# Four raw weight buffers, from the eighth projection tile on, in a hybrid decoder step

## The chip, the cores and the metric

The kernel runs as one program on the eight cores of one Trainium2 chip. A core has TensorE (PE, matmuls, with the loading of their weights shown as PEld), VectorE (DVE), ScalarE (ACT), GpSimd (POOL) and SyncE (SP), which issues most transfers; 16 DMA engines move the data. The metric is the time on the device in microseconds (us) of the slowest core. The clock that TensorE was granted is given as a share of its full 2.4 GHz; its other level is 1.2 GHz.

## What is computed

One layer of a decoder: a normalised and modulated input is projected, four groups of heads work on parts of the projection, and a second projection brings the result back.

```python
def _pre(x, c, norm_g, w_ada, b_ada, w_in):
    mod = jnp.einsum("nd,de->ne", jax.nn.silu(c), w_ada) + b_ada
    shift, scale, gate = jnp.split(mod[:, None, :], 3, axis=-1)
    h = _rmsnorm(x, norm_g) * (1.0 + scale) + shift
    z = jnp.einsum("nld,de->nle", h, w_in)
    return _split_proj(z), gate
...
def _post(x, gate, branches, gate_paths, w_out):
    y = jnp.concatenate([b.astype(x.dtype) * jax.nn.silu(gp)
                         for b, gp in zip(branches, gate_paths)], axis=-1)
    return x + gate * jnp.einsum("nle,ed->nld", y, w_out)
```

The branches are pooling over 2 to 16 tokens, dilated attention in windows (6 heads, dilations 1, 4 and 16), a gated convolution over 3 tokens, and window attention (4 heads). There are 2048 prompt tokens and 8 samples with caches; the width is 1024 and everything is float32.

## The kernel before

A core has 256 tokens of the prompt and one sample, with the neighbouring tokens that its windows reach. Matmuls keep float32 precision by splitting both operands into a high and a low part and adding three products (`three`, lines 661 to 663: high by high, low by high, high by low).

**Setup** (to about 117 us): the modulation, the normalised tokens `h_hi` and `h_lo` (transposed, columns are tokens, in a part a of 640 columns and a part b), and the values v, which go out to DRAM.

**Projections** (about 117 to 281 us): 26 tiles of 128 output columns, in the order `PROJ`: dk0 dq0 dk1 dq1 dk2 dq2 sk0 sq0 sq1 pu0 pg0 pu1 pg1 ch0 dg0 ch1 cg0 cc0 and so on. Tiles are counted from 0 here: tile 4 is dk2, the last of the dilated keys, tile 7 is sq0, the eighth. Only the dk tiles read part a of h. A tile takes one to four groups of 24 matmuls (sk, pu, ch and cc two, dk four, the others one); group n fills PSUM bank n % 2, so it waits until group n - 2 was evacuated (`emptied`).

The weights of a tile pass three steps. SP loads 512 KB into a raw buffer (`raw_load`, line 522 for these tiles); ScalarE casts that to the high part (`raw_high`, line 1043), VectorE subtracts for the low part (`raw_low`, line 1299). The numbering is r = tile + 4, because the four loads of the value weights come first; after tile 25 come the nine of `w_out`. There are two raw buffers, `w_raw[r % 2]`: load r waits until the subtraction of r - 2 is done (`split_done`). High and low parts have three buffers, so cast and subtraction of tile t wait for the matmuls of tile t - 3.

In the loop over tiles, ScalarE and VectorE take the cast and the subtraction of tile t + 2 first and evacuate tile t after them:

```python
for t in range(NT):
    if 0 < t < NT - 2:
        raw_high(4 + t + 2)
    for n in of_tile[t]:
        if by_act(n):
            evac(n)
```

VectorE has the same with `raw_low`, then `shift_column(t)`, which writes the bias `zb` that each evacuation of tile t waits for, on ScalarE too. An engine carries out its instructions in order.

GpSimd waits for the last dk tile and then loads v back from DRAM into the place of h's part a (line 602, 3.6 MB); when that has landed it stores keys and values to the outputs (line 629).

**Attention and output** (from about 281 us): logits go to three buffers `lg`, of which `lg[0]` and `lg[1]` lie in the place of h's part a too; the first is written by VectorE in `slot(0)`, in the loop's iteration for tile 23. Then the second projection, with `w_out` cast in the same way, and the final norm.

Of the kernel before, what the change touches and what calls it, by code (L numbers as in the profile page):

```python
# [20 lines left out]
P = 128  # L21
D = 1024
# [11 lines left out]
Y = 9  # L34
# [23 lines left out]
NT = len(PROJ)  # L58
# [79 lines left out]
def build_program(nc, a):  # L138

    with ExitStack() as ctx:  # L140
# [17 lines left out]
        def sem(name):  # L158
            return ctx.enter_context(nc.semaphore(name))
# [6 lines left out]
        gate_bc = keep.put("gate_bc", [P, D])  # L166
# [83 lines left out]
        v16 = av.put("v16", [P, 8, 384])  # L250
        svt_at = av.at
        svt = av.put("svt", [P, 6, P])
        lg = [av.put(f"lg{b}", [P, 1024]) for b in range(2)]
        lg.append(Plan(lg2_at).put("lg2", [P, 1024]))
        p_t.append(Plan(lg2_at + 4096).put("p_t2", [P, D]))
        gate_r = av.put("gate_r", [P, P])
# [41 lines left out]
        small_loaded = sem("small_loaded")  # L298
        ada_loaded = [sem(f"ada_loaded{b}") for b in range(2)]
        x_loaded = [sem(f"x_loaded{b}") for b in range(4)]  # L300
        raw_loaded = [sem(f"raw_loaded{b}") for b in range(2)]
        zeroed = sem("zeroed")
        c_ready = sem("c_ready")
        strip_half = sem("strip_half")
# [118 lines left out]
        def last_tile(*names):  # L423
            return tiles_of(*names)[-1]

        RAWS = 4 + NT + Y


        class Unit:
# [68 lines left out]
        @block.sync  # L498
        def _(sp):
            def ada_load(n):  # L500
                j, r = ADA_ORDER[n // 2], n % 2
                if n >= 2:
                    sp.wait_ge(strip_half, n - 1)
                sp.dma_start(ada[n % 2][:], wv[:, 4 * r:4 * r + 4, 512 * j:512 * j + 512]).then_inc(ada_loaded[n % 2], 16)

            def x_load(i):
                c0, rows = TILES[TILE_ORDER[i]]
                if i >= 4:
                    sp.wait_ge(xt_done, i - 3)
                sp.dma_start(x_in[i % 4][0:rows, :], a["x_rows"][c0:c0 + rows, :]).then_inc(x_loaded[i % 4], 16)  # L510

            def raw_load(r):
                if 2 <= r < 4 + NT + 2:
                    split_done(sp, r - 2)
                if r - 2 >= 4 + NT:
                    sp.wait_ge(row_mm, r - 2 - 4 - NT + 1)
                    sp.wait_ge(wo_scaled, r - 2 - 4 - NT + 1)
                if r < 4:
                    sp.dma_start(w_raw[r % 2][:].rearrange("p (k c) -> p k c", k=2), a["w_v"][:, 2 * r:2 * r + 2, :]).then_inc(
                        raw_loaded[r % 2], 16)  # L520
                elif r < 4 + NT:
                    sp.dma_start(w_raw[r % 2][:], a["w_tiles"][r - 4]).then_inc(raw_loaded[r % 2], 16)
                else:
                    sp.dma_start(w_raw[r % 2][:], a["w_out"][r - 4 - NT]).then_inc(raw_loaded[r % 2], 16)

            sp.dma_start(c_sb[:], a["c_t"]).then_inc(c_loaded, 16)
            ada_load(0)
            ada_load(1)
            sp.wait_ge(zeroed, 2)
            sp.dma_start(mod[0:2, :], a["b_ada"]).then_inc(mod_loaded, 16)  # L530
            sp.dma_start(consts[:, 0:C_EARLY], a["const"][:, 0:C_EARLY]).then_inc(const_loaded, 16)
            raw_load(0)
            raw_load(1)
            ada_load(2)
            sp.dma_start(g_bc[:], a["norm_g"]).then_inc(mod_loaded, 16)
            x_load(0)
            ada_load(3)
            raw_load(2)
            raw_load(3)
            for i in range(1, 6):  # L540
                x_load(i)

            for what, n in ((ada_load, 4), (ada_load, 5), (x_load, 6), (x_load, 7), (ada_load, 6), (ada_load, 7), (x_load, 8),
                            (x_load, 9), (ada_load, 8), (ada_load, 9), (x_load, 10), (ada_load, 10), (ada_load, 11)):
                what(n)
            for r in range(4, 6):
                raw_load(r)
            for name, t in (("pool_scale", pool_scale), ("conv_w", conv_w), ("state_u", state_u),
                            ("state_z", state_z), ("neg_sink", neg_sink)):
                sp.dma_start(t[:], a[name]).then_inc(small_loaded, 16)  # L550
            sp.dma_start(sink_col[SWA_ROW:SWA_ROW + NHS, :], a["sink_col"]).then_inc(small_loaded, 16)
            sp.dma_start(consts[:, C_EARLY:], a["const"][:, C_EARLY:]).then_inc(late_loaded, 16)
            sp.dma_start(a["pool_s"][0:14, :], a["pool_rows"][1:15, :]).then_inc(out_stored, 16)
            sp.dma_start(a["conv_s"][0:1, :], a["conv_rows"][1:2, :]).then_inc(out_stored, 16)
            for r in range(6, RAWS):
                raw_load(r)

            sp.wait_ge(pv_done, PDIL)
            sp.dma_start(x_own[:], a["x_rows"][OWN0:SAME, :].rearrange("(b q) d -> q b d", q=P)).then_inc(end_loaded, 16)
            sp.dma_start(final_g[:], a["final_g"]).then_inc(end_loaded, 16)  # L560
            sp.dma_start(x_s[:], a["x_rows"][SAMPLE0:SAMPLE0 + 1, :]).then_inc(end_loaded, 16)
            sp.wait_ge(y_ready, 1)
            sp.dma_start(a["y_sample"], r_s[:]).then_inc(out_stored, 16)
            sp.wait_ge(y_ready, 2)
            sp.dma_start(a["y_prompt"][0:P, :], resid[:, 0, :]).then_inc(out_stored, 16)
            sp.wait_ge(y_ready, 3)
            sp.dma_start(a["y_prompt"][P:OWN, :], resid[:, 1, :]).then_inc(out_stored, 16)
            sp.wait_ge(out_stored, 16 * 5)
            sp.wait_ge(columns_stored, 16 * 7)
            sp.wait_ge(own_stored, 16)  # L570

        @block.gpsimd
        def _(pool):
# [11 lines left out]
            for r in range(2, 4):  # L585
                pool.wait_ge(raw_hi, r + 1)
                k = slice(2 * r, 2 * r + 2)
                nc.gpsimd.tensor_tensor(wv_lo[:, k, :], w_raw[r % 2][:].rearrange("p (k c) -> p k c", k=2),
                                        wv_hi[:, k, :].bitcast(F32), ALU.subtract).then_inc(wv_split, 1)
            for i in range(11):  # L590
                v_store(i)
# [67 lines left out]
        def _(pe):  # L659
# [208 lines left out]
            def sample_row_parts(j):  # L868

                for k in range(Y):  # L870
                    if scale_slot(k) != j:
                        continue
                    r = 4 + NT + k
                    pe.wait_ge(raw_loaded[r % 2], 16 * (r // 2 + 1))
                    if k == 0:
                        pe.wait_ge(ys_ready, 1)
                    for c in range(4):
                        m = pe.matmul(psum[32 * c:32 * c + 32, 7, 0:256], y_t[:, k, OWN:OWN + 1].broadcast_to([P, 32]),  # L878
                                      w_raw[r % 2][:, 256 * c:256 * c + 256], start=(k == 0), stop=(k == Y - 1))
                    m.then_inc(row_mm, 1)  # L880

            def decode(s):
# [119 lines left out]
        def _(act):  # L1002
# [15 lines left out]

            def raw_high(r):

                act.wait_ge(raw_loaded[r % 2], 16 * (r // 2 + 1))
                raw = w_raw[r % 2][:]
                if r < 4:
                    dst, raw = wv_hi[:, 2 * r:2 * r + 2, :], raw.rearrange("p (k c) -> p k c", k=2)
                elif r < 4 + NT:
                    t = r - 4
                    if t < 2:
                        act.wait_ge(strip_half, 12)
                    elif t == 2:
                        act.wait_ge(row_done, 6)  # L1030
                    else:
                        tile_done(act, t - 3)
                    dst, raw = w_hi[t % 3][:], raw.rearrange("p (k c) -> p k c", k=KD)
                else:
                    k = r - 4 - NT
                    if k == 0:
                        tile_done(act, NT - 1)
                    if k == 7:
                        branches_done(act)
                        act.wait_ge(columns_stored, 16 * 7)  # L1040
                    act.wait_ge(wo_scaled, k + 1)
                    dst, raw = wo_hi[k][:], wo[k][:]
                nc.scalar.copy(dst, raw).then_inc(raw_hi, 1)  # L1043
# [174 lines left out]
        def _(dve):  # L1218
# [61 lines left out]
            def raw_low(r):  # L1280

                dve.wait_ge(raw_hi, r + 1)
                raw = w_raw[r % 2][:]
                if r < 2:
                    k = slice(2 * r, 2 * r + 2)
                    dst, hi, raw = wv_lo[:, k, :], wv_hi[:, k, :], raw.rearrange("p (k c) -> p k c", k=2)
# [14 lines left out]
            def scale_out(k):  # L1301

                r = 4 + NT + k
                dve.wait_ge(raw_loaded[r % 2], 16 * (r // 2 + 1))
                if k == 0:
                    tile_done(dve, NT - 1)
                if k == 7:
                    dve.wait_ge(columns_stored, 16 * 7)
                dve.tensor_tensor(wo[k][:], w_raw[r % 2][:], gate_bc[:], ALU.mult).then_inc(wo_scaled, 1)

            dve.memset(c_silu[:], 0.0).then_inc(zeroed, 1)
            dve.memset(mod[:], 0.0).then_inc(zeroed, 1)
# [477 lines left out]
```

## Time and profile before

| | |
|---|---|
| Median of 3 runs | 387.19 us (383.46 to 389.87) |
| The profiled execution | 386.78 us |
| Span of its slowest core, core 3 | 385.0 us |
| Spans of the eight cores | 372.5 to 385.0 us |
| Mean granted clock of the cores | 0.960 to 0.981 |

The span is from the first to the last instruction of a core; the time on the device is what the execution took in all. The profile below is that of core 3 where no other is named.

### The profile page before, as it was taken

The page shows a single profiled execution, that of the slowest core. Times are in us where ns is not written, and L with a number is a line of the kernel's source. Part 1 is how long each engine was busy: PE and PEld are TensorE (multiplying, and loading weights), DVE is VectorE, ACT ScalarE, POOL GpSimd, SP SyncE. Part 2 cuts the span into 40 slices and gives each one's busy share as a digit, 9 for nine tenths or more (in the row PEclk, how much of TensorE's full clock was granted, in tenths as well). Part 3 has the DMA queues.
Part 4 walks back from the last instruction along what each step waited for, and adds up shares of the span by engine and source line. Part 5 has one row for each costly group of instructions (what it writes and reads, how often), then busy time and mean ns, then how long its engine had stood idle before and what let it go on. Part 6 is the DMA issues. An engine that isn't in the chain of part 4 may idle for free.

```text
span 385.0 us, 6001 instructions; the slowest of 8 cores (372.5 to 385.0 us)
## 1 busy us (share of the span) xinstructions
PE 334.9 (87%) x2484; PEld 275.2 (71%) x2484; DVE 168.7 (44%) x308; ACT 141.1 (37%) x249; POOL 32.8 (9%) x47
## 2 busy tenths in 40 slices
PE   1254989999999999999986998998989999889793
PEld 0003968686669899999976897967967778556582
DVE  3145534643130141312233844463446888952432
ACT  1235644322230042223341426221545868750321
POOL 0004000000010020016060000010000000200000
PEclk9997899999999999999998999996999999999698
DMA  7996797916941051309959452853103212600002
GB/s 199 289 296 212 196 298 233 318 43 206 344 148 77 2 198 54 111 0 242 344 64 168 132 172 63 108 104 113 54 2 114 109 57 80 238 2 0 0 2 109
DMA packets 18372, 52.93 MB, mean 137 GB/s; under 512 B 2711, under 2 KB 3000, under 8 KB 18214
## 3 DMA queue, kind: packets, MB, share of 16 engines
q1 hardware_dynamic: 15544, 43.88, 39.2%
q0 software_dynamic: 2800, 8.65, 7.0%
q8 instruction: 20, 0.33, 0.4%
q14 instruction: 8, 0.07, 0.1%
HBM read 47.97 MB, written 4.57 MB: 136 GB/s over the span
## 4 chain that ended last, share of the span: by engine, by line
PE 74%; DMA 15%; DVE 4%; ACT 3%; issue 2%; SPq 0%; DVEq 0%; ACTq 0%
PE psum L661 17%; PE psum L662 16%; PE psum L663 16%; DMA ada<-w_ada 5%; PE psum L808 5%; PE psum L865 5%; DMA w_raw<-w_tiles 5%; PE psum L822 4%; DMA g_bc<-norm_g 3%; DMA x_in<-x_rows 2%; PE psum L678 2%; PE psum L707 2%; PE psum L694 1%; DVE w_lo L1299 1%; PE psum L878 1%
## 5 line engine op out<-in xcount | busy, mean ns | idle before, releaser
L661 PE MATMUL psum<-h_hi_b,w_hi 128*128 128x260 f32 (+3 forms) x288 | 87.1, 302 | 6.9 <-DVE z_u L1389 3.4
L662 PE MATMUL psum<-h_lo_b,w_hi 128*128 128x260 f32 (+3 forms) x288 | 86.2, 299 | 0.0
L663 PE MATMUL psum<-h_hi_b,w_lo 128*128 128x260 f32 (+3 forms) x288 | 86.0, 298 | 0.0
L661 PEld LDWEIGHTS psum<-h_hi_b,w_hi 128*128 128x128 f32 x288 | 56.1, 195 | 9.1 <-DVE w_lo L1299 5.6
L663 PEld LDWEIGHTS psum<-h_hi_b,w_lo 128*128 128x128 f32 x288 | 56.2, 195 | 0.0
L662 PEld LDWEIGHTS psum<-h_lo_b,w_hi 128*128 128x128 f32 x288 | 56.1, 195 | 0.0
L1299 DVE TENSOR_TENSOR w_lo<-w_raw,w_hi 128x1024 fp32r<-128x1024 f32 x26 | 31.7, 1224 | 51.7 <-ACT w_hi L1043 47.3
L1043 ACT CAST w_hi<-w_raw 128x1024 fp32r<-128x1024 f32 x26 | 27.2, 1049 | 34.6 <-DMA w_raw<-w_tiles 21.1
L678 PE MATMUL psum<-ada,c_silu 128*32 128x512 f32 x96 | 14.8, 715 | 11.7 <-DMA ada<-w_ada 11.7
L1008 ACT ACTIVATE gate_bc<-x_in 128x1024 f32<-128x1024 f32 (+1 forms) x11 | 11.6, 1059 | 26.5 <-DMA x_in<-x_rows 26.5
L1127 ACT ACTIVATE lg<-lg,stats 128x1024 f32<-128x1024 f32 (+1 forms) x20 | 19.1, 954 | 4.6 <-DVE stats L1468 4.6
L661 PE MATMUL psum<-wv_hi,h_hi_b 128*128 128x512 f32 (+1 forms) x48 | 20.1, 419 | 0.0
L662 PE MATMUL psum<-wv_lo,h_hi_b 128*128 128x512 f32 (+1 forms) x48 | 18.9, 395 | 0.0
L663 PE MATMUL psum<-wv_hi,h_lo_b 128*128 128x512 f32 (+1 forms) x48 | 18.8, 393 | 0.0
L822 PE MATMUL psum<-consts,lg 128*128 128x128 f32 (+1 forms) x128 | 18.3, 281 | 0.4 <-ACT p_t L1140 0.4
L1142 ACT COPY p_t<-psum 128x1024 f32<-128x1024 f32 x12 | 12.1, 1011 | 13.7 <-PE psum L822 13.7
L707 PE MATMUL psum<-consts,x_in 128*128 128x128 f32 (+1 forms) x88 | 12.0, 282 | 5.5 <-DVE x_in L1265 5.5
L678 PEld LDWEIGHTS psum<-ada,c_silu 128*32 128x32 f32 x96 | 2.4, 117 | 20.0 <-issue 11.8
L1468 DVE CUSTOM_DVE_ANT_0 lg<-psum,consts 128x1024 f32<-128x1024 f32 x12 | 14.2, 1220 | 5.0 <-PE psum L808 5.0
L808 PE MATMUL psum<-kd,q 64*32 64x128 f32 (+4 forms) x216 | 15.2, 364 | 1.0 <-DVE stats L1468 0.9
L1232 DVE TENSOR_TENSOR mod<-mod,psum 128x512 f32<-128x512 f32 x6 | 4.1, 689 | 26.8 <-PE psum L678 24.0
L822 PEld LDWEIGHTS psum<-consts,lg 128*128 128x128 f32 (+1 forms) x128 | 13.5, 139 | 3.2 <-issue 2.8
(232 smaller groups left out, 590.7 us busy)
## 6 DMA issues: line engine op xcount, KB each, us to landing
w_raw<-w_tiles SPq DMA_DIRECT2D x26, 512.0 KB, 5.0
ada<-w_ada SPq DMA_DIRECT2D x12, 1024.0 KB, 9.9
x_in<-x_rows SPq DMA_DIRECT2D x10, 512.0 KB, 8.9
w_raw<-w_out SPq DMA_DIRECT2D x9, 512.0 KB, 3.8
w_raw<-w_v SPq DMA_DIRECT2D x4, 512.0 KB, 10.3
consts<-const SPq DMA_DIRECT2D x1, 1947.0 KB, 12.9
v<-v_dram POOLq DMA_DIRECT2D x4, 384.0 KB, 8.0
v<-v_dram POOLq DMA_DIRECT2D x1, 1536.0 KB, 14.5
```

Source lines behind the costliest of these rows:

```text
L661: pe.matmul(out, hi, mhi, start=start, stop=False)
L662: pe.matmul(out, hi, mlo, start=False, stop=False)
L663: return pe.matmul(out, lo, mhi, start=False, stop=stop)
L678: m = pe.matmul(psum[32 * c:32 * c + 32, b, :], c_silu[:, 4 * r + c, :], ada[n % 2][:, c, :], start=(r == 0), stop=(r == 1))
L707: m = pe.transpose(dst[:, k, :], x_in[i % 4][0:rows, k * P:k * P + P], ident[0:rows, 0:rows])
L808: m = pe.matmul(psum[r0:r1, b, at:at + k_.shape[-1]], q_, k_, start=True, stop=True)
L822: m = pe.transpose(psum[0:w, 4 + x // 512, x % 512:x % 512 + P], lg[s % 3][:, x:x + w], ident)
L865: m = pe.matmul(o, v, pt, start=(x == 0), stop=(x == last))
L1043: nc.scalar.copy(dst, raw).then_inc(raw_hi, 1)
L1127: nc.scalar.activation(lg[s % 3][:, 0:u.width], lg[s % 3][:, 0:u.width], ACT.Exp, scale=-1.0, bias=stats[:, c:c + 1], accum_out=stats[:, c ...
L1299: dve.tensor_tensor(dst, raw, hi.bitcast(F32), ALU.subtract).then_inc(raw_split, 1)
L1468: dve.tensor_tensor_reduce(out=lg[s % 3][:, 0:u.width], in0=src, in1=u.off, scale=u.slope, scalar=neg_sink[:, u.head:u.head + 1] if u.swa ...
```

## The change

Two more raw buffers, `w_raw[2]` and `w_raw[3]`, are laid over `lg[0]` and `lg[1]`. From r = `RAW_WIDE` = 11 (tile 7) to the last projection tile the loads go round four buffers, beginning with the new ones; before and after that they go round the first two. `raw_buf(r)` names the buffer, `raw_turn(r)` how often it was filled by then, `raw_before(r)` the load that filled it before. Load 11 also waits until the matmuls of tile 4 are done, since the new buffers lie in h's part a.

```diff
+        lg_at = av.at
         lg = [av.put(f"lg{b}", [P, 1024]) for b in range(2)]
+        w_raw += [Plan(lg_at + 4096 * b).put(f"w_raw{2 + b}", [P, D]) for b in range(2)]
...
-        raw_loaded = [sem(f"raw_loaded{b}") for b in range(2)]
+        raw_loaded = [sem(f"raw_loaded{b}") for b in range(4)]
...
         RAWS = 4 + NT + Y
+        RAW_WIDE = 4 + last_tile("dk") + 3
+
+        def raw_buf(r):
+
+            if r < RAW_WIDE:
+                return r % 2
+            if r < 4 + NT:
+                return (r - RAW_WIDE + 2) % 4
+            return (r - 4 - NT) % 2
+
+        def raw_turn(r):
+
+            return sum(raw_buf(x) == raw_buf(r) for x in range(0, r + 1))
+
+        def raw_before(r):
+
+            return max([x for x in range(r) if raw_buf(x) == raw_buf(r)], default=-1)
...
             def raw_load(r):
-                if 2 <= r < 4 + NT + 2:
-                    split_done(sp, r - 2)
-                if r - 2 >= 4 + NT:
-                    sp.wait_ge(row_mm, r - 2 - 4 - NT + 1)
-                    sp.wait_ge(wo_scaled, r - 2 - 4 - NT + 1)
+                before = raw_before(r)
+                if 0 <= before < 4 + NT:
+                    split_done(sp, before)
+                if r == RAW_WIDE:
+                    tile_done(sp, last_tile("dk"))
+                if before >= 4 + NT:
+                    sp.wait_ge(row_mm, before - 4 - NT + 1)
+                    sp.wait_ge(wo_scaled, before - 4 - NT + 1)
...
                 elif r < 4 + NT:
-                    sp.dma_start(w_raw[r % 2][:], a["w_tiles"][r - 4]).then_inc(raw_loaded[r % 2], 16)
+                    sp.dma_start(w_raw[raw_buf(r)][:], a["w_tiles"][r - 4]).then_inc(raw_loaded[raw_buf(r)], 16)
...
             def raw_high(r):
 
-                act.wait_ge(raw_loaded[r % 2], 16 * (r // 2 + 1))
-                raw = w_raw[r % 2][:]
+                act.wait_ge(raw_loaded[raw_buf(r)], 16 * raw_turn(r))
+                raw = w_raw[raw_buf(r)][:]
```

The other readers of the raw buffers (`raw_low`, `scale_out`, `sample_row_parts` and GpSimd's subtraction) change in the same way, from `r % 2` and `r // 2 + 1` to `raw_buf(r)` and `raw_turn(r)`.

SP's queue has the loads in the same order before and now. Before, they alternate between buffers 0 and 1, and each waits for `raw_split`, which each subtraction counts up. Now, from the load of tile 7 to that of tile 12; the number behind `w_raw` is the buffer's, in brackets stands the semaphore that a load waits for, and `group_done` is counted up by each group of matmuls:

```order
L544 DMA w_raw2_117<-w_tiles 128x1024 [waits group_done]
L544 DMA w_raw3_118<-w_tiles 128x1024
L544 DMA w_raw0_64<-w_tiles 128x1024 [waits raw_split]
L544 DMA w_raw1_65<-w_tiles 128x1024 [waits raw_split]
L544 DMA w_raw2_117<-w_tiles 128x1024 [waits raw_split]
L544 DMA w_raw3_118<-w_tiles 128x1024 [waits raw_split]
```

No load changed its place in the queue; that of tile 7 now waits for a group of matmuls, that of tile 8 for nothing more, and those of tiles 9 to 12 for the subtractions of tiles 6, 5, 7 and 8.

ScalarE, before, from the cast of tile 7 to that of tile 9, with the evacuations of tiles 5 (`q`) and 6 (`sk`) between them; `raw_loaded` is the landing of a load:

```order
L1043 CAST w_hi1_67<-w_raw1_65 128x1024 [waits group_done,raw_loaded1]
L1086 ACTIVATE q_87<-psum,zb_52,consts_49 128x32x4x2 [waits zb_ready,group_done]
L1084 ACTIVATE q_87<-psum,consts_49 128x2
L1043 CAST w_hi2_99<-w_raw0_64 128x1024 [waits group_done,raw_loaded0]
L1086 ACTIVATE sk_92<-psum,zb_52 128x30 [waits zb_ready,group_done]
L1082 COPY sk_92<-psum 128x3
L1086 ACTIVATE sk_92<-psum,zb_52 128x320
L1043 CAST w_hi0_66<-w_raw1_65 128x1024 [waits group_done,raw_loaded1]
```

And now:

```order
L1065 CAST w_hi1_67<-w_raw2_117 128x1024 [waits group_done,raw_loaded2]
L1108 ACTIVATE q_87<-psum,zb_52,consts_49 128x32x4x2 [waits zb_ready,group_done]
L1106 ACTIVATE q_87<-psum,consts_49 128x2
L1065 CAST w_hi2_99<-w_raw3_118 128x1024 [waits group_done,raw_loaded3]
L1108 ACTIVATE sk_92<-psum,zb_52 128x30 [waits zb_ready,group_done]
L1104 COPY sk_92<-psum 128x3
L1108 ACTIVATE sk_92<-psum,zb_52 128x320
L1065 CAST w_hi0_66<-w_raw0_64 128x1024 [waits group_done,raw_loaded0]
```

No instruction moved on ScalarE; the casts read other buffers and wait for the landings there, each still ahead of the evacuation of the tile two before it.

## Rows read from the trace of the kernel before

**Rows 1.** The page: busy time by engine, then the last chain's shares by line.
```profile
PE 334.9 (87%) x2484; PEld 275.2 (71%) x2484; DVE 168.7 (44%) x308; ACT 141.1 (37%) x249; POOL 32.8 (9%) x47
...
PE psum L661 17%; PE psum L662 16%; PE psum L663 16%; DMA ada<-w_ada 5%; PE psum L808 5%; PE psum L865 5%; DMA w_raw<-w_tiles 5%; PE psum L822 4%; DMA g_bc<-norm_g 3%; DMA x_in<-x_rows 2%; PE psum L678 2%; PE psum L707 2%; PE psum L694 1%; 
```

**Rows 2.** The page's groups: busy us, mean ns of one, idle before, its releaser.
```profile
L1043 ACT CAST w_hi<-w_raw 128x1024 fp32r<-128x1024 f32 x26 | 27.2, 1049 | 34.6 <-DMA w_raw<-w_tiles 21.1
```

**Rows 3.** Chain in order of time, core 3, 181 to 208 us: start, us, what.
```profile
184.30 7.75 DMA w_raw<-w_tiles
...
192.07 1.06 ACT w_hi L1043
...
194.41 10.05 DMA w_raw<-w_tiles
...
206.96 0.49 DVE z_u L1387
...
207.67 0.36 PE psum L661
```

**Rows 4.** 182 to 224 us, cores 0, 3, 5, 6, 7: PE, PEld, DVE, ACT, POOL busy, clock, DMA.
```profile
182.00:224.00 42.00, 37.75 (x292) 35.59 (x291) 19.80 (x43) 14.11 (x25) 6.85 (x8) 0.96 0.66 185
...
182.00:224.00 42.00, 36.77 (x285) 34.71 (x284) 17.80 (x40) 13.31 (x22) 6.92 (x8) 0.96 0.71 180
...
182.00:224.00 42.00, 35.05 (x268) 32.69 (x267) 18.59 (x39) 13.54 (x22) 6.85 (x8) 0.96 0.77 171
...
182.00:224.00 42.00, 38.17 (x296) 35.91 (x295) 19.99 (x46) 13.01 (x22) 5.92 (x8) 0.96 0.80 146
...
182.00:224.00 42.00, 35.04 (x267) 32.60 (x265) 16.61 (x38) 13.72 (x22) 6.43 (x7) 0.96 0.75 175
```

**Rows 5.** The same view, core 3, two shorter stretches.
```profile
181.70:187.30 5.60, 5.60 (x48) 5.60 (x48) 2.05 (x4) 2.05 (x4) 0.00 (x0) 1.00 0.99 358
207.60:212.30 4.70, 4.63 (x26) 4.67 (x27) 1.04 (x4) 0.39 (x1) 0.00 (x0) 0.64 0.84 125
```

**Rows 6.** Cores: span in us, mean granted clock.
```profile
core 0: 384.2 us, clock 0.965
...
core 3: 385.0 us, clock 0.965
...
core 5: 384.6 us, clock 0.970
core 6: 379.7 us, clock 0.960
core 7: 384.0 us, clock 0.973
```

**Rows 7.** Loads issued at 155.7, 173.8, 177.2 (us to landing); queues, 182 to 192.
```profile
w_raw<-w_tiles SPq DMA_DIRECT2D x1, 512.0 KB, 3.9
...
w_raw<-w_tiles SPq DMA_DIRECT2D x1, 512.0 KB, 7.7
...
w_raw<-w_tiles SPq DMA_DIRECT2D x1, 512.0 KB, 9.8
...
q0 software_dynamic: 694, 2.26, 63.7%
q1 hardware_dynamic: 321, 1.18, 35.1%
```

**Rows 8.** Timeline, core 3: GpSimd, ScalarE, VectorE, ScalarE, TensorE; start, us.
```profile
171.59 0.72 POOL L602 DMA_DIRECT2D v<-v_dram  x1 [33.93 <-PE psum L663]
...
171.03 0.53 ACT L1086 ACTIVATE kd<-psum,zb 128x320 f32<-128x320 f32 x1 [6.49 <-PE psum L663]
...
172.52 1.23 DVE L1299 TENSOR_TENSOR w_lo<-w_raw,w_hi 128x1024 fp32r<-128x1024 f32 x1 [4.47 <-ACT w_hi L1043]
...
174.18 0.81 ACT L1086 ACTIVATE q<-psum,zb,consts 128x256 f32<-128x256 f32 x1 [1.69 <-DVE zb L1349]
...
177.63 0.32 PE L661 MATMUL psum<-h_hi_b,w_hi 128*128 128x354 f32 x1
```

More of the change, by code:

```diff
@@ L512, in raw_load @@
             def raw_load(r):
-                if 2 <= r < 4 + NT + 2:
-                    split_done(sp, r - 2)
-                if r - 2 >= 4 + NT:
-                    sp.wait_ge(row_mm, r - 2 - 4 - NT + 1)
-                    sp.wait_ge(wo_scaled, r - 2 - 4 - NT + 1)
+                before = raw_before(r)
[6 more added lines that the diff above has]
+                    sp.wait_ge(wo_scaled, before - 4 - NT + 1)
                 if r < 4:
-                    sp.dma_start(w_raw[r % 2][:].rearrange("p (k c) -> p k c", k=2), a["w_v"][:, 2 * r:2 * r + 2, :]).then_inc(
-                        raw_loaded[r % 2], 16)
+                    sp.dma_start(w_raw[raw_buf(r)][:].rearrange("p (k c) -> p k c", k=2), a["w_v"][:, 2 * r:2 * r + 2, :]).then_inc(
+                        raw_loaded[raw_buf(r)], 16)
                 elif r < 4 + NT:
-                    sp.dma_start(w_raw[r % 2][:], a["w_tiles"][r - 4]).then_inc(raw_loaded[r % 2], 16)
+                    sp.dma_start(w_raw[raw_buf(r)][:], a["w_tiles"][r - 4]).then_inc(raw_loaded[raw_buf(r)], 16)
                 else:
-                    sp.dma_start(w_raw[r % 2][:], a["w_out"][r - 4 - NT]).then_inc(raw_loaded[r % 2], 16)
+                    sp.dma_start(w_raw[raw_buf(r)][:], a["w_out"][r - 4 - NT]).then_inc(raw_loaded[raw_buf(r)], 16)
             sp.dma_start(c_sb[:], a["c_t"]).then_inc(c_loaded, 16)
@@ L587, in _ @@
                 k = slice(2 * r, 2 * r + 2)
-                nc.gpsimd.tensor_tensor(wv_lo[:, k, :], w_raw[r % 2][:].rearrange("p (k c) -> p k c", k=2),
+                nc.gpsimd.tensor_tensor(wv_lo[:, k, :], w_raw[raw_buf(r)][:].rearrange("p (k c) -> p k c", k=2),
                                         wv_hi[:, k, :].bitcast(F32), ALU.subtract).then_inc(wv_split, 1)
@@ L873, in sample_row_parts @@
                     r = 4 + NT + k
-                    pe.wait_ge(raw_loaded[r % 2], 16 * (r // 2 + 1))
+                    pe.wait_ge(raw_loaded[raw_buf(r)], 16 * raw_turn(r))
                     if k == 0:
@@ L878, in sample_row_parts @@
                         m = pe.matmul(psum[32 * c:32 * c + 32, 7, 0:256], y_t[:, k, OWN:OWN + 1].broadcast_to([P, 32]),
-                                      w_raw[r % 2][:, 256 * c:256 * c + 256], start=(k == 0), stop=(k == Y - 1))
+                                      w_raw[raw_buf(r)][:, 256 * c:256 * c + 256], start=(k == 0), stop=(k == Y - 1))
                     m.then_inc(row_mm, 1)
@@ L1282, in raw_low @@
                 dve.wait_ge(raw_hi, r + 1)
-                raw = w_raw[r % 2][:]
+                raw = w_raw[raw_buf(r)][:]
                 if r < 2:
@@ L1303, in scale_out @@
                 r = 4 + NT + k
-                dve.wait_ge(raw_loaded[r % 2], 16 * (r // 2 + 1))
+                dve.wait_ge(raw_loaded[raw_buf(r)], 16 * raw_turn(r))
                 if k == 0:
@@ L1308, in scale_out @@
                     dve.wait_ge(columns_stored, 16 * 7)
-                dve.tensor_tensor(wo[k][:], w_raw[r % 2][:], gate_bc[:], ALU.mult).then_inc(wo_scaled, 1)
+                dve.tensor_tensor(wo[k][:], w_raw[raw_buf(r)][:], gate_bc[:], ALU.mult).then_inc(wo_scaled, 1)
             dve.memset(c_silu[:], 0.0).then_inc(zeroed, 1)
```

## The prediction

> **What bounds the kernel now.** I read the page first. TensorE is busy for 87% of the span, and projection matmuls (L661 to L663) hold the larger part of the chain that ended last; but the chain by line also has 5% of `DMA w_raw<-w_tiles`, weights coming in [rows 1]. The group of the cast (L1043) says the same from the other side: ScalarE stands idle 34.6 us before its 26 casts, 21.1 of them until such a load lands [rows 2]. The chain in order of time shows where: from 184 to 208 us it runs load, cast, load, cast, then an evacuation on VectorE, then the matmul at 207.67 that had waited for it [rows 3]. So TensorE doesn't wait for weights as such. Its group n needs the PSUM bank that group n-2 filled; the evacuation of tile t stands on ScalarE and VectorE behind the cast and the subtraction for tile t+2; and that cast waits for its load. A late load of tile t+2 holds the bank of tile t.
>
> The price is read per core, since the slowest ends the run. In the 42 us from 182 to 224, TensorE is idle 42.00 - 37.75 = 4.25 us on core 0, 5.23 on core 3, 6.95 on core 5, 3.83 on core 6 and 6.96 on core 7, and the mean granted clock is 0.96 on all five [rows 4]. Of its levels of 2.4 and 1.2 GHz, a mean of 0.96 is 8% of 42 us at the lower, 3.4 us, which do the work of 1.7: another 1.7 us lost. The row of core 3 from 207.60 to 212.30 is such a place: one tile's 24 matmuls take 4.6 us at 0.64, just after the wait of 3.4, where two such tiles take 5.6 at 1.00 [rows 5]. Losses: 5.9 us (core 0), 6.9 (core 3), 8.7 (5), 5.5 (6), 8.7 (7). Taken from the spans [rows 6], these leave 378.3, 378.1, 375.9, 374.2 and 375.3. What lies outside the span is 386.78 - 385.0 = 1.8 us.
>
> **Removed: the waits from tile 9 on.** A load into one of two buffers can't be issued before the subtraction two tiles back; that put the loads of tiles 9 to 14 beside GpSimd's reloads of v (from 171.6 [rows 8]) and its later stores; those of tiles 9 and 10 took 7.7 and 9.8 us against 3.9 in a quiet stretch [rows 7], and the two in the chain 7.75 and 10.05 [rows 3]. With four buffers the load of tile t waits for tile t-4, so from tile 11 on each is issued some two tiles earlier, about 6 us of TensorE work (two tiles of one group: 5.6 us [rows 5]), and I expect the waits of rows 4 from tile 12 on to go whole. What is late next there is nothing that a row shows: cast t waits for tile t-3 to be done, which TensorE sets itself.
>
> **Added: a later start of tiles 7 and 8.** The new buffers lie where h's low part is read by the dk projections, so the load of tile 7 waits for the last dk tile, done at 171.0 (the evacuation that waited for the same matmul starts at 171.03 [rows 8]). Before, this load had long landed. On SP's queue stand behind it the loads of tiles 8, 9 and 10, which now go out within about 1 us of it: 9 and 10 some 2 and 5 us earlier than before (173.8 and 177.2), 7 some 15 us later (155.7) and 8 by a little less. The wait on ScalarE for tile 7 holds the evacuation of tile 5, for tile 8 that of tile 6.
>
> From landing to a free bank is 3.6 us: cast 1.05 [rows 2], subtraction 1.23, and from its end at 173.75 to the end of the evacuation at 175.0 another 1.25 [rows 8], with 0.1 between. TensorE wants tile 6's second group at 177.63 [rows 8], tile 7 at 181.7, tile 9 at 187.3 [rows 5], its second group about 190.2, tile 10 about 193.2. So the loads of tiles 7 to 11 must land by 174.0, 178.1, 183.7, 186.6 and 189.6, each later by what TensorE has lost till then.
>
> The first load goes out at 171.1, just before GpSimd's reloads, so I give it the quiet 3.9: 175.0, a stall of 1.0. (Zero would need a landing 2.9 after the issue.) The spacing of those behind it isn't shown, since no trace has four in a queue. Upper bound: the load issued at 177.23 was queued behind that of 173.78 and landed at 187.0, 5.5 us after it [rows 7]. Lower bound: both queues moved 3.44 MB in the 10 us from 182, so an even half gives 512 KB in 3.0 us [rows 7]. At 3.0 only the first stall is left: 1.0 in all. At 5.5 the landings are 175.0, 180.5, 186.0, 191.5 and 197.0, and the stalls 1.0 + 1.4 + 0 + 2.5 + 2.5 = 7.4. I take the middle, 4.3, since the queue now stays full, while before the load of tile 11 was issued only at 184.3 [rows 3], late in its predecessor's flight: 175.0, 179.3, 183.6, 187.9, 192.2, stalls 1.0 + 0.2 + 0 + 0.1 + 1.3 = 2.6 us.
>
> On the share, the row has SP's queue (q1) with 321 packets against 694 of GpSimd's (q0) [rows 7], a third. The Trainium skill's page "DMA: Bandwidth & Descriptors", section "Queues, rings and completion order", says that each DMA engine takes turns between the queues that have work, packet by packet. By that rule two full queues would share evenly, so the spacing would be 3.0 and the sum 1.6 us lower than mine; with the third that the row has it would be near 5 and the sum higher. The row is of a queue that was not full all the time, so no run here decides it yet.
>
> **What costs nothing.** No engine gets an instruction more or in another place; only buffer names and the waits of SP's loads change. GpSimd's reloads of v get two loads more beside them (1 MB, 3 us at 344 GB/s), but TensorE reads none of it before the decode's values at tile 19. The load of w_out 0 waits for tile 25's subtraction where it waited for tile 24's; its first readers wait for the last projection anyway, which has tile 25's own 24 matmuls and the tile's before them still to come; without that cover it would cost a load, 3.9. lg's buffers are first written in the iteration that follows their last weights, by the engine that read them.
>
> **The sum.** Core 0: 384.2 - 5.9 + 2.6 = 380.9; core 3: 385.0 - 6.9 + 2.6 = 380.7; core 5: 378.5; core 6: 376.8; core 7: 377.9. Slowest 380.9, with 1.8 outside 382.7. The profiled execution (386.78) stands 0.4 below the median shown (387.19), so I say 382.5, 1.2% under the median.
>
> **Rivals.**
> - *The loads share the engines badly and give it back.* With a spacing of 5.5 the stalls are 7.4, two of them above 2 us; a wait of 3.4 was followed by a lower clock [rows 5], so 1.6 more could come: core 0 at 384.2 - 5.9 + 7.4 = 385.7 up to 387.3, a time of 387.5 to 389. For it: the row of 9.8 us. Against: GpSimd's reloads run out by 193, so the last stalls shrink; with those at half it is 385 to 387. Chance 0.2.
> - *Slower: the first load doesn't land first.* If the four loads of one burst progress together instead of one after the other, tile 7's lands when nearly all 2 MB are in, with about as much of GpSimd's beside it: 4 MB at 344 GB/s is 12 us, so 184 to 185. Tile 6's second group then waits to 188, 10 to 11 us, with 1.6 to 3 for the clock: core 0 at 378.3 + 13 = 391, a time of 393. It decides from a landing later than about 180, where new losses exceed the 5.9 removed. Against: of the loads of 173.78 and 177.23 the first landed 5.5 before the second [rows 7]. Chance 0.06.
> - *All of it is won.* If the first load lands by 174 and the spacing is near 3, core 0 ends at 378.3 to 379.3: 380 to 381, lower still if the shorter run spares a fall of the clock further on. Chance 0.2.
> - *It does not do what it says*: the waits stay because the casts wait for tiles and not for loads. The 21.1 us of [rows 2] speak against it; this would give 386 to 388 and lies within the first rival's chance.
>
> **How the numbers follow.** The forecast case, 381 to 385, has 0.54. The range runs from 377.5 (all won, clock included) to 389 (first rival), and leaves out the slower one and little else. Two per cent, about what a measurement of this kernel can tell from no change, is 7.7 us: faster than 379.4 needs all won and more, 0.16; slower than 394.9 needs the slower rival at its worst, 0.04; the rest, 0.80, is within.
>
> **What would show it.** Right: from tile 11 on casts start when TensorE frees their weight buffer, not when a load lands; the 1.8 and 3.4 us waits are gone; TensorE's idle time from 182 to 224 falls under 3 us on every core; a wait of 0.5 to 2 us at tile 6's second group and little at tile 7; loads of tiles 8 to 11 landing 3 to 5.5 us apart. Wrong: a wait above 3 us at tile 6 or 7, a first landing after 177, waits at tiles 12 to 15 as long as before, or a slowest core that lost its time outside 171 to 224 us.

## The result, and the profile after

The changed kernel takes 383.14 us (median of 20 runs, 381.36 at the least) beside 387.64 us for the kernel before (20 runs, 383.46 at the least). The ratio is 0.9915, 95% interval 0.9890 to 0.9941: faster, by less than the 2% that counts as a difference here. The medians, here and below, count every execution; the ratios leave out those in a slower state, such as the 408.48 and 415.49 us of the change, in which four cores had mean clocks of 0.82 to 0.85. The forecast was 382.5 us. The profiled execution took 383.7 us, and its slowest core is core 1.

On the page, the chain by line has 1% left of the weights coming in, where it had 5% [rows 1]. The cast's group (now L1065) stands idle 27.9 us, most of that until TensorE frees a weight buffer; before it was 34.6, most of it until a load landed [rows 2].

```profile
PE 337.0 (88%) x2484; PEld 275.7 (72%) x2484; DVE 169.7 (44%) x308; ACT 140.8 (37%) x249; POOL 31.7 (8%) x47
...
PE psum L683 18%; PE psum L684 17%; PE psum L685 17%; DMA ada<-w_ada 9%; PE psum L830 5%; PE psum L887 5%; PE psum L844 4%; PE psum L700 3%; PE psum L729 2%; PE psum L716 1%; DMA w_raw<-w_tiles 1%; PE psum L900 1%; PE psum L709 1%; PE psum L856 1%; DVE x_in L1287 1%
...
L1065 ACT CAST w_hi<-w_raw 128x1024 fp32r<-128x1024 f32 x26 | 27.1, 1047 | 27.9 <-PE psum L685 14.7
```

The stretch of [rows 4], 182 to 224 us, on cores 0 to 7 in order (stretch, its length, busy time of PE, PEld, DVE, ACT and POOL, clock, DMA share, GB/s):

```profile
182.00:224.00 42.00, 42.00 (x328) 40.35 (x327) 23.45 (x50) 14.64 (x25) 6.22 (x8) 0.92 0.84 201
...
182.00:224.00 42.00, 42.00 (x327) 40.35 (x326) 22.11 (x49) 14.92 (x26) 5.91 (x8) 0.92 0.85 205
...
182.00:224.00 42.00, 42.00 (x326) 40.33 (x326) 19.99 (x46) 15.70 (x29) 6.96 (x8) 0.90 0.83 176
...
182.00:224.00 42.00, 42.00 (x321) 40.35 (x320) 21.03 (x49) 15.42 (x28) 6.10 (x8) 0.90 0.86 213
...
182.00:224.00 42.00, 42.00 (x313) 40.35 (x312) 20.28 (x45) 14.81 (x28) 5.91 (x8) 0.89 0.88 222
...
182.00:224.00 42.00, 42.00 (x330) 39.95 (x329) 20.04 (x46) 16.15 (x30) 5.90 (x8) 0.93 0.72 190
...
182.00:224.00 42.00, 42.00 (x332) 40.35 (x331) 22.27 (x50) 14.65 (x25) 5.96 (x8) 0.93 0.87 226
...
182.00:224.00 42.00, 42.00 (x331) 40.35 (x331) 20.01 (x46) 16.34 (x30) 5.91 (x8) 0.93 0.83 199
```

TensorE does not wait at all: 42.00 of 42.00 us on every core, where 3.8 to 7.0 us were missing on the five cores of [rows 4]. But it is not at full speed: the mean clock is 0.89 to 0.93, lower than the 0.96 that it had with the waits. Four stretches of core 1: inside the part at the lower clock, behind it, and two near the end, in the second projection:

```profile
193.00:200.00 7.00, 7.00 (x54) 7.00 (x53) 1.88 (x3) 2.45 (x4) 0.00 (x0) 0.81 1.00 320
214.00:221.00 7.00, 7.00 (x57) 5.35 (x56) 4.83 (x11) 1.75 (x4) 0.54 (x1) 1.00 0.85 74
...
366.00:371.20 5.20, 5.20 (x24) 4.23 (x23) 3.26 (x6) 2.44 (x7) 0.00 (x0) 1.00 0.01 3
371.20:374.00 2.80, 2.80 (x13) 2.31 (x12) 0.24 (x1) 0.00 (x0) 0.00 (x0) 0.81 0.46 187
```

0.81 is neither of the levels that the trace of before has (1.00 and 0.5; the 0.64 of [rows 5] is a mean of these). It is granted on all eight cores, from 188 to 197 us on, for 15 to 22 us, and the two cores of each of the pairs 0 and 1, 2 and 3, 4 and 5, 6 and 7 have it for the same time (17.7, 22.3, 15.2 and 15.2 us). Cores 0 and 1 have it once more from 371 us, for 7 us, in a part that the change leaves alone; the DMA share just before was 0.01.

The one new wait is at tile 6's second group. The chain of core 1 in order of time (start, us, what):

```profile
171.17 4.69 DMA w_raw<-w_tiles
...
175.89 1.06 ACT w_hi L1065
...
178.11 0.16 DVE zb L1371
...
178.94 0.23 ACT q L1106
...
179.22 0.43 PE psum L683
```

Tile 7's load holds the cast, this the subtraction and the bias, these the evacuation of tile 5, and that the bank which TensorE wants: 1.28 us of waiting at 179.22. On cores 0 to 7 the wait is 1.13, 1.28, 0, 1.43, 1.94, 0, 1.34 and 0 us; core 4 then ran 3.4 us at half clock. No wait is left at tiles 7 to 16. The spans, beside those of [rows 6]:

```profile
core 0: 381.6 us, clock 0.957
core 1: 381.8 us, clock 0.966
core 2: 372.8 us, clock 0.971
core 3: 380.0 us, clock 0.967
core 4: 379.8 us, clock 0.966
core 5: 373.1 us, clock 0.970
core 6: 378.2 us, clock 0.966
core 7: 372.8 us, clock 0.970
```

From the first matmul of tile 9 to that of tile 17, the slowest core took 45.18 us before (core 3) and 39.63 now (core 1): 5.55 us won. From tile 5 to tile 9 it took 16.48 and now 18.01: 1.53 given back. Up to tile 5 and behind tile 17 the two cores differ by 0.8 more, and the spans by 3.2.

Loads now: time from issue to landing of tile 7's load on cores 1, 4 and 5, of tile 9's and of tile 11's on core 1; then both queues of core 1 from 176 to 190 us, when both are full (packets, MB, share of the engines), beside [rows 7].

```profile
w_raw<-w_tiles SPq DMA_DIRECT2D x1, 512.0 KB, 4.7
...
w_raw<-w_tiles SPq DMA_DIRECT2D x1, 512.0 KB, 5.4
...
w_raw<-w_tiles SPq DMA_DIRECT2D x1, 512.0 KB, 3.3
...
w_raw<-w_tiles SPq DMA_DIRECT2D x1, 512.0 KB, 8.8
...
w_raw<-w_tiles SPq DMA_DIRECT2D x1, 512.0 KB, 11.0
...
q0 software_dynamic: 567, 1.91, 52.3%
q1 hardware_dynamic: 561, 2.05, 45.1%
```

A load of tiles 7 to 16 takes up to 12.8 us now (before, up to 14.7), and from tile 8 on that costs nothing, since it is issued early enough. On core 1 those of tiles 7 to 13 land from 175.87 to 195.79, 3.3 us apart in the mean; on the eight cores it is 3.2 to 3.5.

### The profile page after: what moved, and what is told of

The parts are those of the page before. It is cut to its first block, busy times and chain, and to the rows that moved or that the text cites. A ratio compares the mean times of both kernels' runs of the same rounds, so it can differ in the third digit from the quotient of the medians.

```text
span 381.8 us, 6001 instructions; the slowest of 8 cores (372.8 to 381.8 us)
## 1 busy us (share of the span) xinstructions
PE 337.0 (88%) x2484; PEld 275.7 (72%) x2484; DVE 169.7 (44%) x308; ACT 140.8 (37%) x249; POOL 31.7 (8%) x47
## 4 chain that ended last, share of the span: by engine, by line
PE 80%; DMA 11%; DVE 3%; issue 2%; ACT 2%; SPq 0%; DVEq 0%; ACTq 0%
PE psum L683 18%; PE psum L684 17%; PE psum L685 17%; DMA ada<-w_ada 9%; PE psum L830 5%; PE psum L887 5%; PE psum L844 4%; PE psum L700 3%; PE psum L729 2%; PE psum L716 1%; DMA w_raw<-w_tiles 1%; PE psum L900 1%; PE psum L709 1%; PE psum L856 1%; DVE x_in L1287 1%
## 5 line engine op out<-in xcount | busy, mean ns | idle before, releaser
L1065 ACT CAST w_hi<-w_raw 128x1024 fp32r<-128x1024 f32 x26 | 27.1, 1047 | 27.9 <-PE psum L685 14.7
L700 PE MATMUL psum<-ada,c_silu 128*32 128x512 f32 x96 | 15.6, 753 | 13.0 <-DMA ada<-w_ada 13.0
L844 PE MATMUL psum<-consts,lg 128*128 128x128 f32 (+1 forms) x128 | 18.3, 281 | 0.4 <-ACT p_t L1162 0.4
L830 PE MATMUL psum<-kd,q 64*32 64x128 f32 (+4 forms) x216 | 15.2, 365 | 1.0 <-DVE stats L1490 0.9
L683 PE MATMUL psum<-wo_hi,y_hi 128*128 128x512 f32 x36 | 15.5, 431 | 0.5 <-DVE y_lo L1580 0.5
```

Of the source, the lines that this page charges most:

```text
L683: pe.matmul(out, hi, mhi, start=start, stop=False)
L700: m = pe.matmul(psum[32 * c:32 * c + 32, b, :], c_silu[:, 4 * r + c, :], ada[n % 2][:, c, :], start=(r == 0), stop=(r == 1))
L830: m = pe.matmul(psum[r0:r1, b, at:at + k_.shape[-1]], q_, k_, start=True, stop=True)
L844: m = pe.transpose(psum[0:w, 4 + x // 512, x % 512:x % 512 + P], lg[s % 3][:, x:x + w], ident)
```

## The experiments

Two theories stood for what the change doesn't win: **T1**, tile 7's load, which now waits for tile 4's last matmul, gives back 1 to 2 us at tile 6's second group; **T2**, the clock of 0.81, which could be the price of a TensorE that no longer stops. A third was open on the gain: **T3**, whether it takes four buffers at all, or only fewer reloads of v beside the loads. Three sets of runs, each on one chip: the first four kernels, the next four, the last three. Each ratio is to the kernel before, run in the same set. "Tiles 9 to 17" means from the first matmul of tile 9 to that of tile 17.

**1. Four buffers from tile 9 on.** Tiles 7 and 8 are loaded early again, as before the change. The last tile's load goes to buffer 0, since its turn would be buffer 2, where logits stand by then.

```diff
-        RAW_WIDE = 4 + last_tile("dk") + 3
+        RAW_WIDE = 4 + last_tile("dk") + 5
...
+            if r == 4 + NT - 1:
+                return 0
```

> Four buffers from tile 9 on instead of tile 7, so the loads of tiles 7 and 8 go into the first two buffers early, as before the change. If the wait of 1.1 to 1.9 us at tile 6's second group is the price of the late load of tile 7, it goes on every core and the time falls by 1 to 1.5 us against the change (about 382). If instead the time is set by the lower clock of 0.81 that follows from TensorE working without a pause, the wait goes but 0.81 starts as early or earlier and takes half of it back: 382.5 to 383.

Measured: 379.6 us, ratio 0.98 (0.9735 to 0.9866). There is no wait at tile 6 on any core, tiles 5 to 9 take 16.48 us as before the change, and tiles 9 to 17 take 37.88 to 38.45 with the clock at 1.00: no 0.81 either.

**2. The reload of v after tile 13**, all else as in the change.

```diff
-            tile_done(pool, last_tile("dk"))
+            tile_done(pool, PROJ.index(("ch", 0)))
```

> The change, with GpSimd's reload of v held back until the matmuls of tile 13 are done (it was the last dk tile, 4). Theory 1, the clock of 0.81 comes from unbroken TensorE work beside busy DMA engines: with the DMA engines half idle from 175 to 210 the clock stays at 1.00 there, tiles 9 to 13 take 6.05 and 3.04 us again, and the time falls by 1.5 to 3 us against the change (380 to 381.5); 0.81 may come behind 212 instead. Theory 2, it comes from unbroken TensorE work alone: 0.81 from about 190 to 210 as in the change, time 382 to 383. In both the load of tile 7 lands about 4 us after its issue instead of 4.5 to 5.

Measured: 403.93 us, ratio 1.0276 (1.0138 to 1.0413), a clear miss. Cores 0 and 1 of the profiled execution had a clock of 0.81 from 138 us on, for 117 us, so cores 2 to 7 are read for the rest. That stretch begins before tile 4, so before the four buffers and without the reload. Cores 0 and 2, 140 to 165 us, the same work at two clocks:

```profile
140.00:165.00 25.00, 24.13 (x144) 23.82 (x143) 5.97 (x11) 5.14 (x9) 0.00 (x0) 0.81 0.14 47
...
140.00:165.00 25.00, 24.12 (x160) 23.82 (x159) 5.97 (x11) 5.68 (x10) 0.00 (x0) 1.00 0.18 65
```

The new wait is in a place that I had not costed. Waits of core 2 from 240 to 270 us (who, for what: us in total, times, longest):

```profile
PE psum L932 <- DMA dec_kv<-dec_v: 15.9, 1, 15.9
```

GpSimd's queue on the same core (start, us, engine, line; in brackets the idle time before it and what ended that):

```profile
215.56 4.81 POOL L624 DMA_DIRECT2D v<-v_dram  x7 [78.42 <-PE psum L685]
...
235.92 1.64 POOL L645 TENSOR_TENSOR svt<-svt,vb 128x640 f32<-128x640 f32 x1 [12.10 <-DMA dec_vn<-v_dram]
...
241.68 0.85 POOL L663 DMA_DIRECT2D dec_kv<-dec_v  x1
```

Behind the reload on GpSimd stand the addition of the value bias, the stores, and the load of the decode's values, which TensorE waits for in the decode. Tiles 17 to 22 took 40 to 49 us instead of 31. The run still tells two things. From tile 9 to tile 17 cores 2 to 7 took 37.88 us: without the reload beside them nothing is late. And the load of tile 7 on core 2 took as long as in the change, though no reload ran:

```profile
w_raw<-w_tiles SPq DMA_DIRECT2D x1, 512.0 KB, 5.2
```

The loads behind it landed 2.3 and then 1.3 us apart there, against 3.3 beside the reload.

**3. Two buffers, the reload spread** over tiles 4 to 12 (T3).

```diff
+            tile_done(pool, 5)
             v_load(v1[:, 3:5, :], dil[OWN0:SAME]
...
+                tile_done(pool, 6 + e)
                 v_load(v4[:, e], dil[512
...
+            for f in range(0, 8, 2):
+                tile_done(pool, 8 + f // 2)
+                v_load(v16[:, f:f + 2, :], dil[0:SAME].rearrange("(q f) c -> q f c", f=8)[:, f:f + 2, :])
+            tile_done(pool, 12)
```

> The kernel before (two raw buffers), with GpSimd's reload of v spread over tiles 4 to 12, one piece of 128 to 384 KB per tile, instead of all at tile 4. If the buffers are what removes the waits, two of them still leave each load two tiles from its use: waits of 2 us or more in sum between 182 and 224 stay, and the time is 385 to 387. Rival: the waits came from the burst of the reload alone and the buffers were not needed: waits under 1 us, time 381 to 383, as with the change.

Measured: 386.76 us, ratio 1.0018 (0.9977 to 1.0059). Tiles 9 to 17 take 37.88 us on all eight cores, as with four buffers, so the waits of before do come from the reload in front of the loads. The time is lost behind them: tiles 17 to 22 take 31 to 42 us. Waits of core 0 from 222 to 245 us:

```profile
ACT w_hi L1048 <- DMA w_raw<-w_tiles: 9.9, 1, 9.9
...
PE psum L666 <- DVE z_c L1390: 9.2, 1, 9.2
```

GpSimd's stores and its load of the decode's values come later too, and with two buffers a load stands beside them: that of tile 19 took 19.8 us on core 0, from 216.1 to 235.9, while theirs went out from 212.1 and landed up to 235.7. The wait has moved; it isn't gone.

**4. A pause of TensorE** ahead of tile 9, by two fills on VectorE that TensorE waits for (T2).

```diff
+                if t == 8:
+                    dve.memset(sum_a[:], 0.0)
+                    dve.memset(sum_b[:], 0.0).then_inc(paused, 1)
...
+                if t == 9:
+                    pe.wait_ge(paused, 1)
```

> The change, with one pause put into TensorE ahead of tile 9 (it waits for two short fills on VectorE, about 1.5 us at 189). Theory 2, unbroken TensorE work alone brings 0.81: the pause puts it off or prevents it, and the 1.5 us paid come back, time within 0.5 us of the change. Theory 1, the DMA engines bring it: 0.81 starts at 188 to 193 as before and the time is 1 to 2 us above the change.

Measured: 383.58 us, ratio 0.9912 (0.9873 to 0.9950). No core has 0.81, but the kernels of 1 and 3 had none in the same set without a pause, so it decides nothing on T2. It does price a pause: 1.6 us ahead of tile 9 on every core. Tiles 5 to 9 take 18.3 to 22.3 us, with the wait at tile 6.

**5. The change once more, unaltered** (T2).

> The changed kernel, unaltered, on the chip that ran the experiments before it. If the granted clock of 0.81 belongs to the change, it is here again: tiles 9 to 16 take 39.4 to 40.1 us from start to start on every core instead of 37.9, the mean granted clock of the cores is about 0.966, and the time is about 383. If it was a thing of the other chip or of that one run, tiles 9 to 16 take 37.9 us, the clock is 0.974 to 0.977 and the time about 381.5.

Measured, on another chip than 1 to 4: 382.08 us, ratio 0.9866 (0.9749 to 0.9983). No core has 0.81, tiles 9 to 17 take 37.88 to 37.97 us, and the mean clock over its executions is 0.977, where the first set of the change had 0.966. The wait at tile 6 is here as in the first profile: 1.21 to 1.87 us on cores 0, 2, 4 and 7, at most 0.18 on the others.

**6. Two buffers, the reload spread early** (T3): parts after tiles 5, 6, 6, 7 and 8, so that it is over sooner.

```diff
+                if e == 1:
+                    tile_done(pool, 5)
                 v_load(v4[:, e], dil[512
...
+            for f, t in ((0, 6), (2, 6), (4, 7), (6, 8)):
+                tile_done(pool, t)
+                v_load(v16[:, f:f + 2, :], dil[0:SAME].rearrange("(q f) c -> q f c", f=8)[:, f:f + 2, :])
```

> Two raw buffers as before the change; GpSimd's reload of v cut up: its first parts after tile 4 as before, three quarters of v4 after tile 5, v16 in four pieces after tiles 6, 6, 7 and 8, the small ones behind it. Theory A (the late loads came from the reload standing in front of them, and the earlier spread lost its gain only because its last pieces landed late): no wait at tiles 9 to 16, 37.9 us for these, 31 us from tile 17 to tile 22 instead of the 31 to 42 of the spread before it, 379 to 381 us. Theory B (two buffers are too few): tiles 9 to 16 take 40 us or more, 385 to 388 us.

Measured: 383.70 us, ratio 0.9943 (0.9892 to 0.9993), between the two theories. Tiles 17 to 22 take 30 to 31 us again, but tiles 9 to 17 take 38.8 to 44.8. TensorE's waits on core 1 from 190 to 226 us:

```profile
PE psum L665 <- ACT z_u L1086: 2.6, 1, 2.6
PE psum L665 <- ACT z_c L1086: 2.4, 1, 2.4
```

**7. Four buffers from tile 9 on, and two loads more** in front of tile 9's (T2, by the bytes).

```diff
                     tile_done(sp, last_tile("dk"))
+                    for b in range(2):
+                        sp.dma_start(w_raw[2 + b][:], a["w_tiles"][7 + b]).then_inc(twice, 16)
+                    sp.wait_ge(twice, 32)
```

> Four buffers from tile 9 on, and two loads more, of tiles 7 and 8 over again into the two new buffers, ahead of the load of tile 9: these have no use, they only make the sync queue carry after tile 4 the bytes that the change carries there (four loads of 512 KB beside the reload). The loads of tiles 9 and 10 wait for them. Theory A (0.81 is granted where TensorE never stops while the DMA engines stay full for as long as in the change): 0.81 comes back between 185 and 212 us, tiles 9 to 16 take 39.4 us or more, 380.5 to 382.5 us. Theory B (the bytes have nothing to do with it): tiles 9 to 16 take 37.9 us, no 0.81, 379 to 380.5 us.

Measured: 388.52 us, ratio 1.0008 (0.9934 to 1.0081), and no 0.81: neither theory gave this time. The loads of tiles 9 and 10 come behind SP's wait for the two others; on core 2 that of tile 9 went out at 179.5 us and landed at 190.3. TensorE stopped for it, so the run decides nothing on T2. Waits of core 2 from 180 to 200 us:

```profile
ACT w_hi L1071 <- DMA w_raw<-w_tiles: 12.3, 2, 12.0
...
PE psum L689 <- ACT q L1112: 6.9, 1, 6.9
```

Holding the needed load back until 1 MB more has landed costs all that the buffers win; what the wait and what the bytes cost isn't told apart here.

**8. The change with the reload spread early** (the edit of 6).

> The change, with the reload of v cut up as in the kernel with two buffers and an early spread. The load of tile 7 meets less of the reload, so the wait at tile 6's second group falls from 1.1 to 1.9 us to under 1. If 0.81 goes with full DMA engines beside TensorE, it is rare or gone here (the DMA engines are not full for so long), tiles 9 to 16 take 37.9 us, 379.5 to 381.5 us. If it goes with the four loads of the change by themselves, it is here as in the change: 382 to 383.5 us.

Measured: 383.17 us, ratio 0.9897 (0.9861 to 0.9933). Tiles 9 to 17 take 37.88 us on seven cores, no 0.81. But the wait at tile 6 is as long as in the change on cores 0, 2, 5 and 7 (1.50 to 1.92 us) and 0 on the others. Core 2, 175 to 200 us:

```profile
PE psum L687 <- ACT q L1110: 1.5, 1, 1.5
```

This run doesn't settle whether the core's own reload makes the first load late, since its first parts still go out behind tile 4. Run 2 does: no reload ran there, and on the late cores of pairs the load took 4.2 to 5.2 us all the same.

**9 and 10. The change, and four buffers from tile 9 on, side by side** (T1).

> The changed kernel unaltered, here to stand on the same chip and beside the same runs of before as the kernel with four buffers from tile 9 on. Expected 381 to 383 us; no stretch at 0.81 if the one in its first profile belonged to that set of runs, and tiles 9 to 16 in 37.9 us; the wait at tile 6's second group 1.2 to 1.9 us on the cores that reach tile 5 last.

> Four buffers from tile 9 on, with more rounds. Theory A (the change gives back 1.2 to 1.9 us, now and then with half clock behind it, at tile 6's second group, because it makes tile 7's load wait for tile 4's last matmul, 15 us later than before; nothing else is lost): this kernel is 1.5 to 2.5 us below the change, 379 to 380.5 us. Theory B (what the change loses lies elsewhere): the two agree within 1 us.

Measured: 382.13 us for the change, ratio 0.9871 (0.9815 to 0.9927), and 380.23 from tile 9 on, ratio 0.9835 (0.9793 to 0.9877): 1.9 us, as T1 says, though the intervals overlap. The spans tell it more closely: a core took 375.3 us in the mean with the change (5 runs of 8 cores) and 374.1 from tile 9 on (6 runs), 379.1 before (8 runs). Core 3 of the change, 171 to 182 and 182 to 224 us:

```profile
171.00:182.00 11.00, 10.00 (x67) 9.70 (x66) 2.59 (x4) 3.58 (x7) 8.12 (x13) 1.00 0.91 256
182.00:224.00 42.00, 42.00 (x344) 40.35 (x343) 23.46 (x50) 15.56 (x27) 6.22 (x8) 1.00 0.88 213
```

Core 0 with four buffers from tile 9 on:

```profile
171.00:182.00 11.00, 11.00 (x78) 11.00 (x77) 2.83 (x5) 4.00 (x8) 7.40 (x12) 1.00 0.55 165
182.00:224.00 42.00, 42.00 (x339) 40.35 (x338) 22.29 (x50) 14.65 (x25) 7.73 (x10) 1.00 0.79 201
```

In TensorE's busy time the only difference is the 1.00 us missing in the first row of the change. Neither has 0.81.

**11. Three buffers from tile 9 on** (T3).

```diff
-                return (r - RAW_WIDE + 2) % 4
+                return (r - RAW_WIDE + 2) % 3
```

> As four buffers from tile 9 on, but these tiles go round three buffers. Theory A (a load needs to be issued about 9 to 13 us ahead of its cast while the reload runs; one buffer more gives one tile's time, 3 to 6 us, more of lead): most of the gain stays, tiles 9 to 16 take 38 to 39.5 us, 380 to 382 us. Theory B (the lead of a third buffer is short where the reload's loads take 13 us): tiles 9 to 16 take 40 us or more on the late cores, 383 to 386 us.

Measured: 382.33 us, ratio 0.9879 (0.9833 to 0.9925); tiles 9 to 17 take 37.9 to 41.5 us. Most of the gain stays, and a cast still waits for its load. Core 6, 185 to 200 us:

```profile
ACT w_hi L1067 <- DMA w_raw<-w_tiles: 3.6, 2, 3.0
...
PE psum L685 <- ACT q L1108: 1.4, 1, 1.4
```

With two, three and four buffers and the reload where it was, the stretch from tile 9 to 17 goes from 40.1 to 47.3 us, to 37.9 to 41.5, to 37.9 to 38.5. On T3: thinning the reload out takes the waits away too (run 3), but it moves the loss or wins only 0.6% (run 6), where four buffers from tile 9 on win 1.7 to 2.0%.

## Why the prediction was right, and where it was not

- **The bound** was read rightly. Late loads of tiles 9 to 14, held back by the reload, were the loss: without that reload (run 2) or with it thinned out (run 3) the same 37.88 us come out as with four buffers.
- **"I expect the waits ... from tile 12 on to go whole"**: they went on all eight cores, in every profile of the change. The loss put on core 3, 6.9 us, measures 45.18 - 37.88 = 7.3 where the clock stays up.
- **The stall of 1.0 at tile 6's second group**: right place and mechanism, mis-sized by core. The first load was given 3.9 us. In the first profile and in runs 2, 4, 5, 8 and 9, 23 of 24 pairs of cores show 3.2 to 3.9 us on the core that issues it earlier in its own span and 4.2 to 5.6 on the other; in the 24th the two issue 0.2 us apart and both take 4.5 and more. The earlier core of a pair waits 0 to 0.5 us, the later one 0.6 to 2.2. It is the later core that was slow before as well (core 0 against 1, 3 against 2, 5 against 4, 7 against 6), so the end pays the larger figure. That the later core meets its neighbour's loads is the likeliest reason, as the reload is excluded by run 2; it wasn't tried by itself. The Trainium skill's "HBM Reference", section "Specifications (TRN2)", says that the two cores of a pair share one memory's bandwidth, which agrees with it.
- **The spacing of 4.3 us** was too long: 3.3 on core 1. I had left the choice between the ends open and taken the middle; the row of one third came from a queue with one or two loads in it, where it now has two to four. So the later stalls of the sum (0.2, 0.1 and 1.3) are all 0, as they would have been at the even half. The Trainium skill's "DMA: Bandwidth & Descriptors", section "Queues, rings and completion order", has two busy queues take turns by packets. Core 1 agrees, with 561 and 567 packets in 14 us; over the eight cores SP's queue had 42 to 58% of them.
- **The clock** was missed: the sum has no term for 0.81. Between tiles 9 and 17 it cost core 1 of the first profile 39.63 - 37.88 = 1.75 us, about what the stalls that did not come would have cost. That the forecast lies 0.6 from the median is in part luck, these two errors taking each other off; in the two later sets, where the change's profiles are free of 0.81, the change takes 382.1.
- **The last step of the sum** went the wrong way: if the profiled execution stands 0.4 below the median, 382.7 becomes 383.1 and not 382.5. In the slower rival, 12 us from 171.1 end at 183, not at 184 to 185.
- **T2** as the cause of that clock falls: runs 5, 8 and 9 do the same unbroken work, beside the same or a thinner reload, without 0.81 on any core. Nor does it need the four buffers or busy DMA engines: cores 0 and 1 have it at the end of the first profile after a DMA share of 0.01, and in run 2 from 138 us on at a share of 0.14, where core 2 does the same work at 1.00. It is commoner in the first set of runs, it seems, whose clocks are 0.962 to 0.973 (means over the cores, in the 17 runs that the ratio rests on) against 0.974 to 0.980 in runs 5 and 9. What that set had besides is not shown; the one profile of the kernel before has no 0.81. So the cause of this clock stays open. The Trainium skill's "TensorE: Matmul & The Clock Gate", section "Seeing it yourself", names a level of 13/16, which is 0.81, that a limit on current sets for a whole die while several of its cores run dense matmuls. The level agrees with these rows. That busy cores bring it does not hold in runs 5, 8 and 9, nor that it takes a whole die in run 2, where cores 2 and 3 stay at 1.00 from 140 to 165 us.
- **The rivals.** "The first load doesn't land first" is out: in the first profile it lands before the others on every core, 5.4 us after its issue at the latest; "the loads share badly" is out from tile 9 on, and "all of it is won" is what four buffers from tile 9 on do, at 379.6 and 380.2 us, about the 380 to 381 given for it. "It does not do what it says" is out too, as the casts' idle time until a load lands fell from 21.1 us to 8.1, with none left from tile 8 on.

## What to carry to other kernels

More buffers for a load pay when the load's lead, not the engine that reads it, is what is short; the profile shows that as a cast which waits for its load while the queue beside it is full. Begin the wider ring only at a load that can't be issued early anyway: a new buffer that becomes free late makes its first load late, and that load was fine before. Size the slack by the slower of two neighbouring cores (4.2 to 5.6 us here, against 3.2 to 3.9), and the spacing by a row of a queue that holds as many loads as yours will.

## What the runs showed of the hardware

- A granted clock of 0.81, for 15 to 22 us in the first profile and 117 us in run 2, equal for both cores of a pair to within 0.4 us. From its first matmul's start to its last one's end, a tile of 24 matmuls takes 3.37 us there and 3.04 at 1.00, the two-group tiles 6.72 and 6.05: 11% more, where the clock alone (1 / 0.81) would make it 23%.
- Four loads of 512 KB in one queue land one after the other: the first as if alone (3.2 to 3.9 us) on the core of a pair that issues it first, 4.2 to 5.6 on the other; the others 1.1 to 2.8 us apart where no reload ran (run 2, cores 2 to 7), and 3.2 to 3.5 in the mean beside a full second queue.
